# The first half of a projection in three sweeps by kind of product, and VectorE's work around it in another order

## The edit

TensorE makes the first half of u in three sweeps over all 16 blocks, one for each kind of product; it waits for the low halves of h and of the panel only in the sweep that reads them. The second half of the modulation's rows stands after the first and after the second sweep, the turn into columns in the middle of the third. VectorE builds tables 0 to 3 after the first four blocks of h, tables 4 to 7 after the second low panel of u, with the low half of the index key before table 7; then come the low halves of the index queries and of k, then powers and doublings, with the scores of heads 0 to 3 between the doublings.

```diff
--- before.py
+++ after.py
@@ -1068,7 +1068,6 @@
                 return v.rearrange("p (s k) -> p s k", s=2)[:, :, 4 * half:4 * half + 4]
 
             acc_read(dve, ACC["x"] + 2 * NT - 1)
-            w1_table(0)
             for half in range(2):
                 part = slice(4 * half, 4 * half + 4)
                 for j in (2 * half, 2 * half + 1):
@@ -1091,11 +1090,24 @@
                     dve.wait_ge(h_whole, k + 1)
                     tt_(h_lo[:, k], hT[:, k], h_hi[:, k].bitcast(F32), ALU.subtract).then_inc(h_split, 1)
                 if half == 0:
-                    for i in range(1, L):
+                    for i in range(4):
                         w1_table(i)
-                    st.settle()
-                    dve.sem_inc(s5_tables, 1)
             lows(PAN["u"] + 1, 1)
+            for i in range(4, L - 1):
+                w1_table(i)
+            n, part = SIDE["lrik"], slice(DI, 2 * DI)
+            dve.wait_ge(ik_top, 2)
+            tt_(ik3[part], side(n)[part, :], ik3[part].bitcast(F32), ALU.subtract).then_inc(side_out[n % 3], 1)
+            w1_table(L - 1)
+            st.settle()
+            dve.sem_inc(s5_tables, 1)
+            for i in range(2):
+                n, part = ACC["iqT"] + i, slice(2 * DI, RIK)
+                v = iqT[part, 4 * i:4 * i + 4].rearrange("p h t -> p (h t)")
+                dve.wait_ge(iq_top, i + 1)
+                tt_(v, acc(n)[part, :], v.bitcast(F32), ALU.subtract).then_inc(acc_out[n % 4], 1)
+            lows(PAN["k"], 1)
+            lows(PAN["k"] + 1, 1)
 
             mag, pc, ps = S[17], S[18], S[19]
             st.do(tt_(mag, S[4], S[4], ALU.mult))
@@ -1111,9 +1123,6 @@
                     st.do(tt_(mag, mag, mag, ALU.mult))
                 st.settle()
                 src = (pc, ps)
-            n, part = SIDE["lrik"], slice(DI, 2 * DI)
-            dve.wait_ge(ik_top, 2)
-            tt_(ik3[part], side(n)[part, :], ik3[part].bitcast(F32), ALU.subtract).then_inc(side_out[n % 3], 1)
             st.do(dve.tensor_copy(rho, mag.unsqueeze(2).broadcast_to([P, GP, NM])))
             def ph_double(m):
                 t = [r_tmp[:, 512 * i:512 * i + GP * m].rearrange("p (g m) -> p g m", g=GP) for i in range(4)]
@@ -1128,34 +1137,31 @@
                     st.do(tt_(pc, S[20], S[21], ALU.subtract))
                     st.do(ts(ps, S[22], 2.0, None, ALU.mult))
                 st.settle()
-            for m in (1, 2):
-                ph_double(m)
-
-            for i in range(2):
-                n, part = ACC["iqT"] + i, slice(2 * DI, RIK)
-                v = iqT[part, 4 * i:4 * i + 4].rearrange("p h t -> p (h t)")
-                dve.wait_ge(iq_top, i + 1)
-                tt_(v, acc(n)[part, :], v.bitcast(F32), ALU.subtract).then_inc(acc_out[n % 4], 1)
-            lows(PAN["k"], 1)
-            lows(PAN["k"] + 1, 1)
-
-            for m in (4, 8, 16, 32):
-                ph_double(m)
-            st.do(dve.memset(rho[:, :, 0:1], 0.0))
-
-            dve.wait_ge(valid_here, 48)
-            for cc in range(2):
-                st.do(tt_(ph[:, cc], ph[:, cc], vblk[:, :].unsqueeze(1).broadcast_to([P, GP, NM]), ALU.mult))
-
-
-            side_copied(dve, SIDE["iw"])
-            for h in range(HI):
+            def score(h):
+                if h == 0:
+                    side_copied(dve, SIDE["iw"])
                 side_copied(dve, SIDE["dots"] + h)
                 if h:
                     dve.wait_ge(score_mul, h)
                     stt(work[:, :], relu[:, h % 2], iw[:, h:h + 1], work[:, :], ALU.mult, ALU.add).then_inc(score_mul, 1)
                 else:
                     ts(work[:, :], relu[:, h % 2], iw[:, h:h + 1], None, ALU.mult).then_inc(score_mul, 1)
+
+            for m in (1, 2, 4):
+                ph_double(m)
+            score(0)
+            ph_double(8)
+            score(1)
+            ph_double(16)
+            score(2)
+            ph_double(32)
+            score(3)
+            st.do(dve.memset(rho[:, :, 0:1], 0.0))
+            dve.wait_ge(valid_here, 48)
+            for cc in range(2):
+                st.do(tt_(ph[:, cc], ph[:, cc], vblk[:, :].unsqueeze(1).broadcast_to([P, GP, NM]), ALU.mult))
+            for h in range(4, HI):
+                score(h)
             dve.wait_ge(score_floor, 1)
             dve.wait_ge(score_mul, HI)
             st.do(tt_(mb, mb, work[:, :], ALU.add))
@@ -1451,7 +1457,7 @@
 
                 return panel(first + 2 * k // kt, width)[:, k % (kt // 2)]
 
-            def channel_slab(name, halves=(0, 1), between=None, split=None):
+            def channel_slab(name, halves=(0, 1), split=None, between=None):
 
                 for half in halves:
                     panel_split(pe, PAN[name] + half)
@@ -1602,14 +1608,25 @@
             for j in range(2):
                 mod_columns(j)
 
-            def in_u(half, a):
-                if a < 2:
-                    mod_rows_of(2 + a)
-                elif a == 2:
-                    for j in range(2, 4):
-                        mod_columns(j)
-
-            channel_slab("u", (0,), in_u, h_split)
+            w = panel_parts(PAN["u"], BW)
+            for i, (wp, hp) in enumerate(PARTS):
+                if i == 0:
+                    pe.wait_ge(high_ready, 1)
+                elif i == 1:
+                    panel_split(pe, PAN["u"])
+                for k in range(4):
+                    pe.wait_ge((h_top, h_split)[hp], k + 1)
+                    for a in range(NB):
+                        n = ACC["u"] + a
+                        if i == k == 0:
+                            acc_free(n)
+                        mm(acc(n)[:, :], w[wp][:, k, P * a:P * a + P], (h_hi, h_lo)[hp][:, k], i == k == 0, False,
+                           front_used if i == 2 and a == k == 3 else None)
+                    if i == 2 and k == 1:
+                        for j in range(2, 4):
+                            mod_columns(j)
+                if i < 2:
+                    mod_rows_of(2 + i)
             panel_here(pe, PAN["iq"])
             pe.wait_ge(small_here, 32)
             for half in range(2):
@@ -1624,7 +1641,7 @@
                 for k in part:
                     mm(side(SIDE["lrik"])[0:LRW, :], small[:, k], hT[:, k], k == 0, k == NK - 1,
                        side_done if k == NK - 1 else None)
-            channel_slab("u", (1,), None, h_split)
+            channel_slab("u", (1,), h_split)
             side_copied(pe, SIDE["iq"])
             pe.wait_ge(iq_half, 1)
             for i in range(2):
```

## The computation

```python
shift, scale, gate = adaln(c, mix_mod_w[l], mix_mod_b[l])
h = rmsnorm(x, mix_pre_g[l]) * (1.0 + scale) + shift
proj = h @ w_in                        # u (s5u), iq, ik, iw, k, v, q, gk ... are column blocks
...
dots = jnp.einsum('bqhd,bsd->bqhs', qib, kif)                  # the indexer, 8 heads
score = jnp.einsum('bqh,bqhs->bqs', wb, jax.nn.relu(dots))
...
ab_re, ab_im = mag * jnp.cos(li * dt), mag * jnp.sin(li * dt)  # S5: powers and tables of these
bb_re = f_re[..., None] * br - f_im[..., None] * bi
bb_im = f_re[..., None] * bi + f_im[..., None] * br
```

## Where the time went without the edit

| | us |
|---|---|
| median of 3 runs | 465.23 |
| the profiled execution | 465.87 |
| its span (slowest core) | 463.8 |
| spans of the cores | 454.5 to 463.8 |
| TensorE busy | 404.2 (87%) |
| VectorE busy | 225.6 (49%) |
| ScalarE busy | 146.2 (32%) |
| GpSimd busy | 85.0 (18%) |
| chain that ended last: TensorE, DMA, GpSimd, VectorE | 60%, 12%, 4%, 3% |

### One profiled run, no edit

One profiled execution on the slowest core, in us unless ns is written; L12 is line 12 of the kernel. 1 busy time (PEld: TensorE's weight loads), 2 busy tenths in 40 slices (PEclk: granted clock), 3 DMA queues, 4 the chain that ended last, 5 costly groups with the idle time before them and its releaser, 6 DMA issues.

```text
span 463.8 us, 5659 instructions; the slowest of 8 cores (454.5 to 463.8 us)
## 1 busy us (share of the span) xinstructions
PE 404.2 (87%) x2160; PEld 214.2 (46%) x2160; DVE 225.6 (49%) x572; ACT 146.2 (32%) x241; POOL 85.0 (18%) x110
## 2 busy tenths in 40 slices
PE   0546999899689978999896989999999599999994
PEld 0413758676566635776432354545344222332531
DVE  2599999995399966310232142222130404444721
ACT  4822054613440114452344233444120321110210
POOL 2582049935100002530320000000000000000000
PEclk9987999999989998999998899999999899999998
DMA  7999644959932458343499999998898469999700
GB/s 207 319 335 331 170 114 114 262 114 263 235 115 92 183 163 290 124 148 98 184 310 326 340 340 338 338 338 330 283 300 283 160 211 306 337 344 332 284 1 23
DMA packets 16714, 108.79 MB, mean 235 GB/s; under 512 B 2128, under 2 KB 2272, under 8 KB 4400
## 3 DMA queue, kind: packets, MB, share of 16 engines
q1 hardware_dynamic: 14560, 103.03, 67.6%
q0 software_dynamic: 1536, 4.48, 3.9%
q10 hardware_dynamic: 592, 0.94, 0.8%
HBM read 106.60 MB, written 1.57 MB: 233 GB/s over the span
## 4 chain that ended last, share of the span: by engine, by line
PE 60%; DMA 12%; POOL 4%; DVE 3%; issue 1%; ACT 1%; SPq 1%; ACTq 0%; DVEq 0%; POOLq 0%
PE bank L1438 57%; DMA h_hi<-panels 5%; DMA r_u<-u_dram 3%; DMA ring<-panels 2%; DMA u_dram<-r_u 2%; PE bank L1937 1%; POOL r_u L587 1%; POOL r_kv L569 1%; POOL r_kv L570 1%; PE bank L1538 1%; PE bank L1856 1%; SPq L504 1%; POOL r L574 1%; DVE ring_r L483 0%; POOL r L575 0%
## 5 line engine op out<-in xcount | busy, mean ns | idle before, releaser
L1438 PE MATMUL bank<-ring,r_s 128*128 128x512 f32 x96 | 45.5, 620 | 6.0 <-DMA ring<-panels 4.6
L1438 PE MATMUL bank<-h_hi_r,highs_r 128*128 128x512 f32 x80 | 33.6, 420 | 6.4 <-DVE h_lo_r L1092 5.2
L1438 PE MATMUL bank<-ring,r 128*64 128x512 f32 (+4 forms) x160 | 35.5, 559 | 0.0
L1399 DVE TENSOR_SCALAR r_s<-bank,cols_sb 128x64 f32<-128x64 f32 x44 | 12.1, 337 | 43.0 <-PE bank L1438 42.9
L1438 PEld LDWEIGHTS bank<-ring,r_s 128*128 128x128 f32 x96 | 18.0, 196 | 31.0 <-issue 23.0
L1438 PE MATMUL bank<-h_hi_r,ring_r 128*128 128x512 f32 x80 | 32.2, 403 | 0.0
L1438 PE MATMUL bank<-h_lo_r,highs_r 128*128 128x512 f32 x80 | 32.1, 401 | 0.0
L1438 PE MATMUL bank<-ring,cpad 128*32 128x512 f32 x168 | 22.6, 619 | 7.0 <-DMA ring<-panels 7.0
L1438 PE MATMUL bank<-highs_r,h_hi_r 128*128 128x512 f32 (+1 forms) x72 | 28.6, 398 | 0.0
L630 ACT ACTIVATE r<-bank 128x512 f32<-128x512 f32 (+1 forms) x28 | 15.6, 600 | 39.4 <-PE bank L1438 27.8
L1438 PE MATMUL bank<-highs_r,h_lo_r 128*128 128x512 f32 (+1 forms) x72 | 27.3, 379 | 0.0
(11 more groups left out here) (363 smaller groups left out, 753.4 us busy)
## 6 DMA issues: line engine op xcount, KB each, us to landing
ring<-panels SPq DMA_DIRECT2D x55, 1024.0 KB, 9.6
highs<-panels SPq DMA_DIRECT2D x10, 1024.0 KB, 13.7
h_hi<-panels SPq DMA_DIRECT2D x10, 1024.0 KB, 12.0
h_lo<-panels SPq DMA_DIRECT2D x10, 1024.0 KB, 11.3
r<-panels SPq DMA_DIRECT2D x8, 1024.0 KB, 10.9
r_kv<-panels SPq DMA_DIRECT2D x3, 1024.0 KB, 8.6
r<-x SPq DMA_DIRECT2D x4, 512.0 KB, 9.2
u_dram<-r_u POOLq DMA_DIRECT2D x1, 1024.0 KB, 9.1
```

Source lines behind the costliest of these rows:

```text
L1399: ts(cb[:, t % 2, r], turned(t)[:, b, s, 2:2 + OWN], col("conv_w", 2 * 2 * NF + ch), col("conv_b", ch), ALU.mult, ALU.add).then_inc(conv_0, 1)
L1438: ins = pe.matmul(dst, w, moving, start=start, stop=stop, **kw)
```

## Timing with the edit

The edit hardly moved the run time (-0.46%).

Over 22 executions of each kernel the change took 464.56 us (median) and the kernel before 465.36 us. The ratio, formed from undisturbed executions alone, is 0.9954, with a 95% interval of 0.9934 to 0.9974: faster by 2.1 us (1.2 to 3.1) of 465.23. Run again unaltered beside the kernel before, on another occasion, the ratio was 0.9895 (0.9832 to 0.9959), from fewer executions.

What follows compares the result with a forecast made beforehand. The chain of waits was taken to run through GpSimd's w2 tables, then the store and reload of u; GpSimd's 0.6 us and a little from earlier copies summed to about 0.8 us gained: 464.4 us, range 461.6 to 467.2.

Steps and rivals of the forecast that it cites:

- The first step, the two waits: TensorE's u projection: first sweep needs only high halves, so starts about 3.2 us earlier; second half of h about 5 us earlier.
- The second step, GpSimd's path: GpSimd's w2 tables beside four S5 tables on VectorE: tables done near 78, GpSimd 0.6 us ahead, not 5.
- The step that failed: Store and reload of u: the chain runs through GpSimd; TensorE's other 2 to 3 us become a longer wait at 123.
- The slower side: S5 tables: worse contention, end near 81, reload 2 us later, longer idle lowers granted clock: 467.2 us; slower at chance 0.25.

## Review

### Why the prediction was right in direction and small in size

The forecast was a gain of 0.8 us, the measured one 2.1 us. It was added up from three steps: TensorE and the split of h come earlier; GpSimd gains almost nothing of that; the end of the stage, the reload of u from memory, moves only with GpSimd. The first two held. The third did not.

**The main cause.** The S5 state products, the first work on TensorE that reads the reloaded u, start 4.1 us earlier on the average core (117.66 in place of 121.74; 118.48 in a second profile of the change). For this two things had to come together. TensorE is ready for them 4.7 us earlier (116.19 in place of 120.85). And the reload of u lands 3.7 us earlier (117.56 in place of 121.25), mostly because the store before it took 5.7 us in place of 8.9. The lead lasts: the mean span over the cores is 4.4 us lower in the profiled executions, and 3.8 lower on a second occasion. The measured time, which is the slowest core's, is 0.46% (2.1 us) lower.

**The whole lead needs both halves of the change.** With the three sweeps alone TensorE began the u projection 3.5 us earlier, but the second reduction of the modulation (which the second half of h waits for) still stood behind seven S5 tables on VectorE (56.9 against 57.5), and the u projection ended only 0.35 us earlier; the ratio was 0.9985 with 1 inside its interval. With VectorE's order alone the reduction came at 53.4, the u projection ended 1.8 us earlier, the state products started 2.3 us earlier, and the ratio was 0.9973 (0.9952 to 0.9993). Together the reduction came at 51.1 and the end of the u projection 5.0 us earlier: more than the sum, because each half uncovers the other's wait. In the measured time no such surplus is seen: the two ratios multiplied give 0.9958, the whole change 0.9954.

**The first step, the two waits, held.** It was that TensorE starts about 3.2 us earlier and that the second half of h is split about 5 us earlier. Measured: 4.0 and 6.0 us. The part of the lead that reaches the end of the u projection was put at 3 to 4 us and measured 5.0.

**The second step, GpSimd's path, held.** It was that four S5 tables on VectorE beside GpSimd's w2 steps take back nearly all of the early split, with the tables done near 78 us and GpSimd 0.6 us ahead. Measured: GpSimd began 6.0 us earlier, its copy after the tables came at 78.09 (0.7 us earlier) and the store of u 0.62 us earlier. That the last number is the forecast one is luck: two traces in which this part has the old order differ by 0.7 us themselves. Three tables beside GpSimd took 14.4 us on core 2, for an estimated 14.0. With three of the tables left out, GpSimd copied at 72.5, and the same w2 step took 0.64 us in place of 0.84. The Trainium skill, page SBUF — State Buffer, section Who interferes with whom, says that a VectorE instruction with both inputs in SBUF and a GpSimd instruction that reads SBUF contend for a shared port pair, which is an exclusive lock. The rows agree in kind, as both engines slow down together (0.42 to 0.86 and 0.64 to 0.84 us). They do not show a strict exclusion: alone the two steps follow each other every 0.34 and 0.60 us, 0.94 in sum, and side by side each engine starts one every 0.79.

**The step that failed: that the reload of u lands a fixed time after GpSimd begins to store it.** So only GpSimd's 0.6 us could count, and TensorE's other 2 to 3 us had to turn into a longer wait. Measured, store and reload together took 20.9 us in place of 24.0 (22.0 in the second profile), and the wait grew by 0.6 us only, from 0.89 to 1.47 (2.0 in the second profile). Had the reload still taken 24.0 us from a store at 96.65, it would have landed at about 120.6, and the lead at the state products would have been about 1.1 us, not 4.1 (an estimate from these rows). The 24.0 became 20.9 because the next panel load, whose place TensorE frees, went out some 4 us earlier, 1.6 to 3.1 us before the store in place of 0.2 to 1.5 us after it. In the kernel before, holding that load until the store had landed changed nothing (ratio 1.0002, 0.9966 to 1.0037): the store took 5.1 us in place of 8.9, but the reload 18.9 in place of 14.8, and TensorE was not ready anyway (120.6). In the changed kernel, letting that load go out only 0.6 us before the store made it slower than before (ratio 1.0059), with TensorE waiting 3.6 to 14.9 us for the reload. So a short store is not the gain by itself, but without the early load the gain is lost.

**A smaller miss: the wait was read from the slowest core.** There TensorE waited 2.71 us for the reload. Over the eight cores it was 0.89 us, and on two cores the reload lay ready 1.2 and 2.5 us before TensorE was. That room is worth about 0.5 us of the average lead: before, the state products started 0.5 us after the reload's landing on the average core.

**The slower side.** It was that contention moves the tables' end to about 81 and the reload 2 us later, and that the longer idle time lowers TensorE's granted clock. With VectorE's order alone the copy did come at 80.3 and the store 1.5 us later than before, and the kernel was still faster, since the panel load was again out of the store's way. The granted clock, as a mean over the cores, was 0.966 in the profile of the kernel before and in the first of the change. It was 0.960 in the profile with the long waits of 3.6 to 14.9 us for the reload, but also in the second profile of the change, so no effect of idle time on it is shown here.

**Luck.** The forecast time was off by 1.3 us only because the slowest core, which sets the time, kept 2.1 us of an average lead of about 4. On the average core the forecast 0.8 us was too small by 3 us or more.

**Open.** What the earlier low halves of k and the scores between the doublings bring was not tried by itself. On the slowest core before, TensorE's timeline from 60 to 145 us has no wait for k's low halves, so a large share is unlikely. Whether the wait for the tables (2.2 us of TensorE at the lag products, on average) still costs time at the end was not settled either: with three tables left out the ratio was 0.9907 beside the change's 0.9895 on the same chip. And why the slowest core gained less than the mean in the first profile (1.0 against 4.4 us) and more than it on the second occasion (5.8 against 3.8) is not explained. In the first profile the slowest core started its state products 3.3 us earlier than the slowest core before, so 2.3 us went later; its TensorE was busy 3.2 us longer for the same 2160 matmuls (407.4 against 404.2 us), at a mean granted clock of 0.957 in place of 0.967.

### What to carry to other kernels

Where two engines hand a chain to each other, look for the wait behind the wait: the sweeps bought little until VectorE was free to read what they produced. Take a wait that is to absorb a gain from all cores, not from the slowest one's page (2.71 us there, 0.89 us on average), and do not take the transfer that ends it as fixed. When an engine that frees buffers moves ahead, its next load moves too; find out which transfer that load meets before and after, and count both bytes in the same stretch, since delaying a load past a store can put it on the reload.

### What the runs showed of the hardware

How long a 1 MB store issued by GpSimd takes hung on when a 1 MB panel load was asked for. On core 4 before, with the panel load 0.2 us after it, the store moved nothing in its first 4 us and landed after 9.8 us; on core 4 of the change, with the panel load 3.1 us ahead, it took 4.7 us. In all eight profiles, a panel load asked for between 0.6 us before and 0.5 us after the store (16 cores) put the store's first packet 3.5 to 7.1 us after its issue. With the panel load at 0.7 us or more after the store, or 2.5 us or more ahead, the first packet came at 1.4 to 1.7 us, and in between (1.5 to 2.5 us ahead) at 2.0 to 3.9. In the changed kernel with the load put 0.6 us ahead of the store, core 5's store took 15.7 us:

```profile
u_dram<-r_u POOLq DMA_DIRECT2D x1, 1024.0 KB, 15.7
```

I had expected the two to share from the start. Why the store stands still is not shown. A w2 step of GpSimd that met VectorE's low half of a panel took 2.61 us where it takes 0.64 alone, about as long as the other engine's whole instruction (2.28 to 2.75 us).
